# The even mixer's convolution and pool projections as products of 512 columns

### Which function is being tuned?

```python
def even_mixer(x, w_in, pool_w, pool_scale, conv_w, conv_b, dt_bias, a_log, d_skip, norm_w, w_out):
    proj = x @ w_in
    ...
    u, z, xbc, dt = jnp.split(proj, [c1, c2, c3], axis=-1)
    y_pool = multiscale_pool(u, pool_w, pool_scale)
    y_ssm = mamba2_ssd(z, xbc, dt, conv_w, conv_b, dt_bias, a_log, d_skip, norm_w)
    return jnp.concatenate([y_pool, y_ssm], axis=-1) @ w_out

def mamba2_ssd(z, xbc, dt, conv_w, conv_b, dt_bias, a_log, d_skip, norm_w):
    ...
    xbc = jax.nn.silu(causal_dwconv_2(xbc, conv_w, conv_b))      # 4 taps over 1536 channels
    xs, bm, cm = jnp.split(xbc, [SSM_D_INNER, SSM_D_INNER + G * N], axis=-1)
    dt = jax.nn.softplus(dt.astype(F32) + dt_bias)
    ...
```

### Which lines change?

The even stage joins the stages whose projection is made in the wide form: the high weights multiply high and low rows in one product of 512 columns, and the low weights add a product of 256 columns to its first half. Both blocks of 128 channels are made in the chunk's first step, in two banks. ScalarE then copies the second half (the products of the low rows) out of PSUM, and VectorE adds the first half to it, in place; the taps, which read PSUM before, read the sum in SBUF. Chunks alternate between banks 0, 1 and 2, 3, and each waits for the sum of the chunk before the last.

```diff
-WIDE = HEADED + ("sc",)
+WIDE = HEADED + ("sc", "even")
...
         if stage == "even":
-            return (3, 0, 1, 2, 3, 0, 1, 2)[n - 1]
+            return 2 * (n % 2)
...
         if stage == "even":
-            return (acc_free(4, 1, 1), (s_zs, 1), (s_zs, 2), acc_free(4, 1, 0), (s_xcv, 1), (s_xcv, 2),
-                    (s_xcv, 3), (s_xcv, 4))[n - 1]
+            return (acc_free(4, 1, 1), (s_zs, 2))[n - 1] if n < 3 else (s_xwide, n - 2)
...
         if stage in ("z1", "z2"):
-            return 3 * t if stage == "z1" else 1 + t
+            return 2 + t if stage == "z1" else t
...
-                "z1": lambda: ((s_xcv, 6), (s_xcv, 5))[t],
-                "z2": lambda: (s_us, t + 1),
-                "even_out": lambda: (s_zs, (3, 5, 6, 4)[2 * t + j]),
+                "z1": lambda: (s_xwide, 7),
+                "z2": lambda: (s_xwide, 8),
+                "even_out": lambda: (s_zs, (5, 6, 3, 4)[2 * t + j]),
...
+    def even_wide(n):
+        if n > 6:
+            return us[:, 2 * (n - 7):2 * (n - 7) + 2, 1:S + 1]
+        return XN[:, n % 2, 512:1024].rearrange("p (a s) -> p a s", a=2)
...
+        def even_low_half(n):
+            bank = f_bank("even", n)
+            act.wait_ge(s_f, F_AT["even", n])
+            copy(even_wide(n), ps[:, bank:bank + 2, S:2 * S]).then_inc(s_xhalf, 1)
...
             if name == "us":
-                act.wait_ge(s_f, F_AT["even", 7 + k[0]])
-                copy(us[:, 2 * k[0]:2 * k[0] + 2, 1:S + 1],
-                     ps[:, f_bank("even", 7 + k[0]), :].rearrange("p (a b) -> p a b", a=2)).then_inc(s_us, 1)
+                even_low_half(7 + k[0])
             elif name == "xconv":
-                m = XBC[k[0]]
-                act.wait_ge(s_f, F_AT["even", 1 + k[0]])
-                first_tap(pair(xb, m), ps[:, f_bank("even", 1 + k[0]), :], "conv_w_2", 2 * m + 36, s_xtap,
-                          ("conv_b_2", 2 * m))
+                m, n = XBC[k[0]], 1 + k[0]
+                if n > 2:
+                    act.wait_ge(s_xcv, n - 2)
+                even_low_half(n)
+                act.wait_ge(s_xwide, n)
+                first_tap(pair(xb, m), XN[:, n % 2, 512:1024], "conv_w_2", 2 * m + 36, s_xtap, ("conv_b_2", 2 * m))
...
+        def even_wide_sum(n, done):
+            bank, d = f_bank("even", n), even_wide(n)
+            dve.wait_ge(s_xhalf, n)
+            tt(d, ps[:, bank:bank + 2, 0:S], d, ALU.add).then_inc(done, 1)
...
             if name == "xconv":
-                m = XBC[k[0]]
-                other_taps(pair(xb, m), ps[:, f_bank("even", 1 + k[0]), :], "conv_w_2", 2 * m, 12, 4,
-                           (s_xtap, 2 * k[0] + 2), s_xcv)
+                m, n = XBC[k[0]], 1 + k[0]
+                even_wide_sum(n, s_xwide)
+                other_taps(pair(xb, m), XN[:, n % 2, 512:1024], "conv_w_2", 2 * m, 12, 4, (s_xtap, 2 * n), s_xcv)
+            elif name == "us":
+                even_wide_sum(7 + k[0], s_xwide)
...
         def pool_sums(g):
             at = 2 * (g % 2)
-            pool.wait_ge(s_us, g // 2 + 1)
+            pool.wait_ge(s_xwide, 7 + g // 2)
```

More of the change, by code:

```diff
@@ L561, in program @@
     s_oh, s_ol = sem("s_heads_hi"), sem("s_heads_lo")
-    s_pw, s_us, s_xtap = sem("s_pool_w_loaded"), sem("s_u_copied"), sem("s_x_tap")
+    s_pw, s_xtap = sem("s_pool_w_loaded"), sem("s_x_tap")
+    s_xhalf, s_xwide = sem("s_x_low_half_copied"), sem("s_x_wide_summed")
     s_xcv, s_xs, s_dtadd = sem("s_x_conv"), sem("s_x_silu"), sem("s_dt_biased")
```

### What does the profiler show before the change?

How to read it: one execution, slowest core, us unless ns; L and a number is a source line. 1 busy time by engine, 2 the same in 40 slices (tenths; PEclk the granted TensorE clock), 3 DMA queues, 4 the chain that set the end, 5 groups by cost and what they waited for, 6 DMA issues and landing times.

```text
span 1201.0 us, 16544 instructions
## 1 busy us (share of the span) xinstructions
PE 1191.7 (99%) x6611; PEld 1025.8 (85%) x6611; DVE 881.1 (73%) x1227; ACT 661.8 (55%) x871; POOL 52.7 (4%) x75
## 2 busy tenths in 40 slices
PE   9999999999999999999999999999999999999997
PEld 8888888888777888888899888888889977888886
DVE  6977989847786798884688877776467667777744
ACT  6545666634566666663587645444337775544430
POOL 0000000000000000000005200000012001000000
PEclk9999999999999999999999999999999999999999
DMA  9755555564534555556434556555526433755530
GB/s 359 248 206 192 174 179 192 187 221 170 195 114 138 188 180 179 203 201 216 160 102 141 185 211 236 191 195 191 179 91 229 176 140 106 253 202 175 198 119 35
DMA packets 32652, 217.80 MB, mean 181 GB/s; under 512 B 3760, under 2 KB 4032, under 8 KB 8000
## 3 DMA queue, kind: packets, MB, share of 16 engines
q1 hardware_dynamic: 30704, 210.39, 49.5%
q0 software_dynamic: 1728, 6.29, 1.6%
q10 hardware_dynamic: 144, 0.07, 0.0%
HBM read 215.67 MB, written 1.05 MB: 180 GB/s over the span
## 4 chain that ended last, share of the span: by engine, by line
PE 99%; DVE 1%; DMA 0%; ACT 0%; issue 0%
PE ps L963 43%; PE ps L893 24%; PE ps L899 14%; PE ps L901 4%; PE ps L915 2%; PE ps L912 2%; PE ps L911 2%; PE ps L1004 1%; PE ps L977 1%; PE ps L1032 1%; PE ps L1014 1%; PE ps L1096 1%; DMA t<-in_cst 0%; PE ps L1042 0%; PE ps L1081 0%; PE ps L926 0%
## 5 line engine op out<-in xcount | busy, mean ns | idle before, releaser
L963 PE MATMUL ps<-t,t 128*128 128x512 f32 (+3 forms) x2328 | 538.4, 387 | 0.0
L1552 DVE TENSOR_TENSOR t<-t,t 128x2048 fp32r<-128x2048 f32 (+3 forms) x200 | 448.8, 2257 | 101.9 <-PE ps L963 87.7
L963 PEld LDWEIGHTS ps<-t,t 128*128 128x128 f32 x2328 | 423.1, 188 | 81.5 <-issue 1.8
L1205 ACT CAST t<-t 128x2048 fp32r<-128x2048 f32 (+3 forms) x200 | 374.6, 1883 | 202.3 <-PE ps L963 106.0
L893 PE MATMUL ps<-t,t 128*128 128x512 f32 x1274 | 305.8, 390 | 0.0
L893 PEld LDWEIGHTS ps<-t,t 128*128 128x128 f32 x1274 | 238.9, 188 | 51.2
L899 PEld LDWEIGHTS ps<-t,t 128*128 128x128 f32 x1456 | 187.2, 191 | 7.4
L899 PE MATMUL ps<-t,t 128*128 128x256 f32 x1456 | 189.5, 283 | 0.0
L1687 DVE TENSOR_REDUCE t<-ps 128x512 f32<-128x1024 f32 x40 | 49.0, 1225 | 44.3 <-PE ps L901 44.3
L1640 DVE SCALAR_TENSOR_TENSOR t<-t,t,t 128x254 f32<-128x254 f32 (+1 forms) x176 | 73.2, 478 | 10.2 <-ACT t L1230 10.2
L1270 ACT CAST t<-t 128x512 fp32r<-128x512 f32 x44 | 27.3, 620 | 91.2 <-DVE t L1671 91.2
(11 more groups left out here) (220 smaller groups left out, 846.0 us busy)
## 6 DMA issues: line engine op xcount, KB each, us to landing
t<-in_wts SPq DMA_DIRECT2D x192, 1024.0 KB, 4.9
t<-in_rows POOLq DMA_DIRECT2D x12, 512.0 KB, 4.4
t<-in_wts SPq DMA_DIRECT2D x4, 528.0 KB, 4.1
t<-in_wts SPq DMA_DIRECT2D x2, 768.0 KB, 4.8
t<-in_wts SPq DMA_DIRECT2D x2, 592.0 KB, 3.8
t<-in_x_in SPq DMA_DIRECT2D x2, 512.0 KB, 4.3
out<-t SPq DMA_DIRECT2D x4, 256.0 KB, 2.0
t<-in_wts SPq DMA_DIRECT2D x2, 256.0 KB, 6.3
```

Of the source, the lines that this page charges most:

```text
L963: ins = mm(ps[:, t_bank(stage, t, j), 0:c1 - c0], a, w[:, k, c0:c1], start=kt == 0 and part == 0, stop=kt == KTS[stage] - 1 and part == 2)
L1205: copy(wh[:, k, 0:w], wraw[:, r, 0:w]).then_inc(s_hi, 1)
L1552: tt(wl[:, k, 0:w], wraw[:, r, 0:w], wh[:, h, 0:w].bitcast(F32), ALU.subtract).then_inc(s_lo, 1)
```

### How long did it take before?

| | |
|---|---|
| median time of three runs | 1202.47 us |
| span of the profiled execution | 1201.0 us |
| TensorE matmuls, busy | 1191.7 us, 99% |
| VectorE, busy | 881.1 us, 73% |
| ScalarE, busy | 661.8 us, 55% |
| chain that ended last | TensorE 99%, VectorE 1% |
| granted TensorE clock | 9 tenths or more in all of the 40 slices |

### What was expected?

The prediction took TensorE, busy 99% of the span, as the bound; early waits of 4.6 us plus 1.4 us later less the 1.6 us gain made +4.4 us, so 1207.0 us, range 1203.6 to 1211.0.

### Did it help?

The kernel now needs 1.0% more time.

The change makes the kernel slower: 1213.52 us median (1213.20 to 1217.14 in five runs) against 1202.48 us before, a ratio of 1.010 (95% interval 1.009 to 1.011), or 11.0 us more. The profiled execution took 1216.4 us, 2.9 us over the median; its span is 1215.1 us. The five runs are spread more than those before, and the spread goes with TensorE's clock: the mean granted clock is 0.997 or 0.998 in the three near 1213 us, 0.995 and 0.994 in the two slowest.

The account below looks back on a forecast made before the run.

Parts of the forecast that it names:

- Gain of the wide form: TensorE's even-stage projection: a wide chunk takes 5.56 us against 5.76 us, so eight give back 1.6 us at most.
- Early waits: TensorE waiting before chunk 3 (1.8 us), chunk 4 (1.3 us) and the B transposes (1.5 us), 4.6 us in all.
- The 1.4 us added for everything later: Chunk 8 in one piece no longer covers the pooled-features wait; VectorE holds 5.4 us more of sums: 1.4 us added.

### Why was the prediction wrong?

The prediction was 1207.0 us, range 1203.6 to 1211.0; it came out at 1213.5. The direction was right and the size was not: +4.4 us by the sum, +11.0 us measured.

- **Gain of the wide form, 1.6 us at most: right.** A chunk takes 5.56 us in the changed kernel, 5.76 us before; eight of them give 1.6 us back. The rest of the account hides it.
- **Early waits, 1.8 + 1.3 + 1.5 = 4.6 us: right in place and nearly in size.** TensorE is idle 1.7, 1.2 and 1.0 us before chunk 3, chunk 4 and the transposes of B. From the first chunk to chunk 5 the stage takes 28.64 us instead of 24.46, 4.2 us more, or 5.0 us with the 0.8 us that four wide chunks give back.
- **The 1.4 us added for everything later: this is the step that failed.** It was one rounded addition for all that comes after chunk 5, and did not follow VectorE and ScalarE further. With the gain of the last four chunks taken off it makes 0.6 us; from chunk 5 to the output projection the profiled execution takes 9.3 us more than before. In the middle execution it is at most 6.8 us, an estimate: the 11.0 us less the early 4.2. The wait it named, for the pooled features behind chunk 8, is not there. TensorE waits in two other places, 2.4 us before the state product and 2.3 us before the fourth y sum, and both waits come from doing a chunk's two blocks in its first step. The product of the third decay group stood between the blocks of chunk 7 and started ScalarE's next steps, with 2.9 us of TensorE work still behind it; now it stands behind both. The second block of chunk 8 covered the way from the transposes of x to the fourth y sum; now it is ahead of them. With the blocks put one after the other again the kernel takes 1209.9 us, so the merging costs 3.6 us. Even so the stretch behind chunk 5 takes 3.1 us more than before, above all in waits of 0.5 to 1.7 us for a VectorE that is 8 us late.
- **The clock was left out altogether.** TensorE was never idle in this stage before, and its granted clock was 1.00. After each of the two late pauses it fell (0.66 over 4.0 us, 0.52 over 6.8 us, between the levels of 2.4 and 1.2 GHz), and 14 products that take 3.76 us at the full clock took 5.36. With the two pauses filled by repeated products of about the same length the clock stayed at 1.00 and the kernel took 1212.05 us: 1.5 us less by the medians, 4.8 us less than the profiled execution. The Trainium skill names a monitor behind this (TensorE: Matmul & The Clock Gate, section Part 1: The HAM clock gate): it sets the clock by how busy the array has been of late. The trace agrees, with 0.66 and 0.52 behind the pauses and 1.00 with them filled.

**The main cause** is the handoff that the wide form needs, which the prediction had for the early waits only. With the narrow products, the banks and the block order of before, and only a copy by ScalarE, an addition's worth of work by VectorE and the taps reading the result, the kernel took 1210.0 us: 7.5 us more than before, where the whole change costs 11.0. Three steps now stand in a row: ScalarE copies (0.6 us), VectorE sums (0.7 us), ScalarE makes the first taps from the sum (1.1 us), and only then VectorE makes its own, after 1.16 us of idle time, six times. Both engines take their steps in order, so all that stands behind is late too: VectorE's last taps start at 645.1 us, before at 636.8. In the chain that ended last (start, duration, line) this stretch has no TensorE in it:

```profile
612.76 0.61 DVE t L1573
...
614.52 2.45 DVE t L1656 x6
616.98 0.61 DVE t L1573
...
617.62 1.09 ACT t L1238 x2
...
618.73 1.28 ACT L1341
...
620.02 1.16 ACT t L1341 x2
```

These are the sum of chunk 2, its taps on VectorE (behind its first taps on ScalarE), the sum of chunk 3, its first taps on ScalarE, a load of function tables, and the SiLUs of chunks 1 and 2 for which TensorE waits. The SiLU of chunk 1 needs nothing of chunk 3, but stands behind its first taps in ScalarE's order, and these now wait for VectorE. Before the change, ScalarE's first taps waited for TensorE alone. The Trainium skill states the order (PSUM — Partial Sum Buffer, section Engine vs sequencer instructions: the queues of ScalarE and VectorE are strictly first in, first out). The trace agrees: the SiLU of chunk 1 starts at 620.02 us, behind chunk 3's first taps, though the taps that it needs were done at 609.96.

The round trip and the added work share the backlog. In the kernel with its blocks one at a time, the first taps were made ahead of the copy (their low-row products left out), so that ScalarE waits for no sum, and every instruction of copy and sum was kept. It took 1206.7 us instead of 1209.9, and VectorE's last taps came 3.6 us earlier; they were still 4.3 us later than before the change, about what six sums take. Of the 4.2 us by which 1206.7 is over 1202.5, most is one wait: chunk 3 needs the banks of chunk 1, whose sum stands behind the softplus on VectorE. TensorE is idle there for 1.9 us, the clock falls behind it, and the stage is 3.0 us late by chunk 5 and only 0.8 us more behind it.

So of the 11.0 us the account is, by the runs: handoff 7.5 (the clock behind its one wait of 3.85 us in it) and merged blocks 3.6. Wide products with paired banks come to about nothing on balance (1209.9 against 1210.0 us): their gain of 1.6 us and a shorter wait before the transposes of B stand against two waits for banks. These shares add up because they are the steps from one kernel to the next. Taken in another order they could be others, since the parts share waits and the clock. How much of the handoff's 7.5 us is the clock was not measured.

### What carries over to other kernels?

A faster form of a product is worth its own time only, here 1.6 us of 1202, while what it asks of the other engines is paid where they work in order: draw the chain copy, sum, first use, next use over both engines, and count each time it changes engine as well as the busy time added. When a step is merged or moved on an engine that is never idle, look for the small steps that stood between its parts: the work behind them was the cover for the answers of the others. And where TensorE was never idle before, a new pause costs more than its length, since the clock may fall behind it (here 1.5 to 4.8 us for two pauses).

### What did the runs show of the hardware that was not expected?

Pauses of about 2 us were enough to lower TensorE's granted clock, though not each time: in the even stage of these kernels it fell behind pauses of 1.87, 2.33, 2.42 and 3.85 us, and did not behind those of 1.20, 1.66 and 1.70 us, each as seen in one profiled execution. The same kernel took 1213.2 us in one execution and 1217.1 us in another, at mean granted clocks of 0.997 and 0.994. Through a filling of small products (32 instructions of 128x64 in 3.68 us, the first half of them part of the kernel) the clock stayed at 1.00.
